# X loaded by quarters, the first two weight units by halves, fewer bias copies, pooling with whole numbers

**Profile.** How to read it: one execution, slowest core, us unless ns; L and a number is a source line. 1 busy time by engine, 2 the same in 40 slices (tenths; PEclk the granted TensorE clock), 3 DMA queues, 4 the chain that set the end, 5 groups by cost and what they waited for, 6 DMA issues and landing times.

```text
span 2113.1 us, 24545 instructions
## 1 busy us (share of the span) xinstructions
PE 2076.8 (98%) x9810; PEld 1722.6 (82%) x9810; DVE 1249.0 (59%) x1616; ACT 1090.4 (52%) x1547; POOL 123.5 (6%) x130
## 2 busy tenths in 40 slices
PE   5999999999999999999999999999999999999998
PEld 4888888888888888888888888878888888878887
DVE  2555666655565556675556655687555555786555
ACT  3444674544464445745445544685444544685443
POOL 1000100000000001000000000060000000160000
PEclk7999999999999999999999999999999999999999
DMA  7655544655555555455555765535555555536553
GB/s 186 203 181 193 181 141 160 197 187 191 180 192 191 180 165 180 144 203 181 179 191 169 248 195 188 179 110 178 191 195 183 194 179 190 176 102 205 184 180 129
DMA packets 105281, 379.44 MB, mean 180 GB/s; under 512 B 12277, under 2 KB 12429, under 8 KB 104912
## 3 DMA queue, kind: packets, MB, share of 16 engines
q1 hardware_dynamic: 102496, 369.07, 53.1%
q0 software_dynamic: 2528, 8.55, 1.6%
q10 hardware_dynamic: 144, 0.26, 0.0%
HBM read 375.20 MB, written 2.63 MB: 179 GB/s over the span
## 4 chain that ended last, share of the span: by engine, by line
PE 94%; DVE 2%; DMA 2%; ACT 1%; issue 1%; POOL 0%; SPq 0%; POOLq 0%; ACTq 0%
PE pb L337 28%; PE pb L339 28%; PE pb L338 28%; PE pb L398 2%; DMA scratch<-scr 2%; DVE scr L1654 1%; PE pb L436 1%; PE pb L362 1%; PE pb L384 1%; PE pb L382 1%; PE pb L383 1%; DVE wlo L1644 1%; PE pb L524 0%; PE pb L497 0%; PE pb L843 0%
## 5 line engine op out<-in xcount | busy, mean ns | idle before, releaser
L1644 DVE TENSOR_TENSOR wlo<-raw,whi 128x1024 fp32r<-128x1024 f32 (+1 forms) x704 | 841.6, 1222 | 247.6 <-ACT whi L1039 243.1
L1039 ACT ACTIVATE whi<-raw 128x1024 fp32r<-128x1024 f32 (+1 forms) x704 | 716.8, 1050 | 289.1 <-PE pb L339 245.9
L337 PE MATMUL pb<-whi,XTh 128*128 128x512 f32 (+2 forms) x1904 | 748.6, 393 | 9.6 <-DVE wlo L1644 9.6
L339 PE MATMUL pb<-whi,XTl 128*128 128x512 f32 (+2 forms) x1904 | 737.4, 387 | 0.0
L338 PE MATMUL pb<-wlo,XTh 128*128 128x512 f32 (+2 forms) x1904 | 736.6, 387 | 0.0
L337 PEld LDWEIGHTS pb<-whi,XTh 128*128 128x128 f32 x1904 | 358.9, 189 | 82.5 <-DVE wlo L1644 11.2
L339 PEld LDWEIGHTS pb<-whi,XTl 128*128 128x128 f32 x1904 | 358.6, 188 | 74.2
L338 PEld LDWEIGHTS pb<-wlo,XTh 128*128 128x128 f32 x1904 | 359.2, 189 | 69.1
L337 PE MATMUL pb<-whi,HTh 128*128 128x512 f32 x816 | 320.0, 392 | 1.0 <-DVE HTl L1654 1.0
L339 PE MATMUL pb<-whi,HTl 128*128 128x512 f32 x816 | 317.8, 390 | 0.0
L338 PE MATMUL pb<-wlo,HTh 128*128 128x512 f32 x816 | 317.6, 389 | 0.0
(11 more groups left out here) (208 smaller groups left out, 1045.9 us busy)
## 6 DMA issues: line engine op xcount, KB each, us to landing
raw<-in_W SPq DMA_DIRECT2D x696, 512.0 KB, 4.3
raw<-in_W SPq DMA_DIRECT2D x8, 264.0 KB, 2.9
scratch<-scr POOLq DMA_DIRECT2D x1, 1536.0 KB, 34.4
scr<-in_bc POOLq DMA_DIRECT2D x2, 640.0 KB, 5.4
X<-in_x SPq DMA_DIRECT2D x2, 512.0 KB, 6.2
scr<-scratch POOLq DMA_DIRECT2D x1, 1024.0 KB, 6.5
scr<-mrow POOLq DMA_DIRECT2D x2, 512.0 KB, 4.2
scr<-in_slope POOLq DMA_DIRECT2D x1, 1024.0 KB, 9.2
```

Of the source, the lines that this page charges most:

```text
L337: pe.matmul(o, ah, bh, start=begin and i == 0, stop=False)
L339: ins = pe.matmul(o, al, bh, start=False, stop=end and done)
L1039: return act.activation(o, i, ACT.Copy, scale=scale)
L1644: dve.tensor_tensor(wlo[u % W_SLOTS][:, 0:c], raw[u % RAW_SLOTS][:, 0:c], whi[u % W_SLOTS][:, 0:c].bitcast(F32), ALU.subtract).then_inc(*u ...
```

**Starting point.**

| what | value |
|---|---|
| median of 3 runs | 2114.55 us (2113.46 to 2116.86) |
| the profiled execution, its time | 2114.95 us |
| its span | 2113.1 us |
| PE busy | 2076.8 us (98%) |
| DVE busy | 1249.0 us (59%) |
| ACT busy | 1090.4 us (52%) |
| DMA, mean | 180 GB/s |
| chain of waits, PE's share | 94% |
| chain of waits, store to `scratch` | 2% |
| `whi` of the first unit starts | 8.83 us |

**Computes.**

```python
x = x + 0.5 * swiglu_ffn(rmsnorm(x, ffn1_norm[i]), ffn1_wi[i], ffn1_wo[i])
...
def multiscale_pool(u, w_grp, scale):
    ...
    for g, w in enumerate(POOL_WINDOWS):          # 2, 4, 8, 16
        sl = slice(g * POOL_GROUP_DIM, (g + 1) * POOL_GROUP_DIM)
        lo = jnp.clip(t - w // 2, 0, S_)
        hi = jnp.clip(t + w // 2, 0, S_)
        csg = cs[..., sl]                         # running sums over the rows
        win_sum = jnp.take(csg, hi, axis=1) - jnp.take(csg, lo, axis=1)
        cnt = (hi - lo).astype(jnp.float32)[None, :, None]
        outs.append(win_sum / cnt - uf[..., sl])
    d = jnp.stack(outs, axis=2)
    y = jnp.einsum("bsgc,gcd->bsgd", d, w_grp.astype(jnp.float32)).reshape(B_, S_, D_POOL)
    return (y * scale.astype(jnp.float32)).astype(u.dtype)
```

**Change tried.**

- X comes as two quarters and a half, and the first two weight units as halves of 512 columns, in the order quarter, two halves, quarter, two halves, half of X, unit 2. `ident` and `gcol` move to ScalarE's queue.
- The first two units are multiplied half by half, each half needing one chunk of 128 columns of X. Chunks 2 and 3 are turned between unit 0 and unit 1, chunks 4 to 7 between unit 1 and unit 2 (before: 0 to 3 ahead of all, 4 to 7 after unit 0). The squares of X follow the first four splits.
- TensorE multiplies zeros, 8 times ahead of the first turns and 5 times after them, instead of 20 turns of `ident`.
- The product of the bias rows moves to the second group; the store to `scratch` has 17 copies of each row instead of 128, its eight loads follow one another, and both stand behind the first norm's root in GpSimd's list.
- Pooling: the window matrix holds whole numbers, fp32r, and multiplies the high and the low part of the values; VectorE multiplies the sum by 1/count (`rn`) as it leaves the bank. The products with the groups' weights come out turned, so four turns per layer go. Their number falls from 8 to 4 per layer, 64x64 to 64x256.
- The orders of TensorE's, ScalarE's and VectorE's lists in that mixer change in places.

```diff
+            def first_unit(u, jobs):
+
+                if u:
+                    for c in (2, 3):
+                        turn_x(0, c)
+                h, l = whi[u], wlo[u]
+                for half in range(2):
+                    c = 2 * u + half
+                    w.wait_ge(*at("lo", u, "a") if half == 0 else at("lo", u))
+                    w.wait_ge(*at("xl", 0, c))
+                    bh, bl = h[:, half * 512:half * 512 + 512], l[:, half * 512:half * 512 + 512]
+                    for t, bank, _, _ in jobs:
+                        o = pb[bank][:, :]
+                        ah, al = XTh[:, c, t * P:(t + 1) * P], XTl[:, c, t * P:(t + 1) * P]
+                        pe.matmul(o, ah, bh, start=c == 0, stop=False)
+                        pe.matmul(o, ah, bl, start=False, stop=False)
+                        ins = pe.matmul(o, al, bh, start=False, stop=False)
+                ins.then_inc(*up("used", u))
...
+                        if (n, g) == (0, 1):
+                            w.wait_ge(*at("rb1"))
+                            w.wait_ge(*at("rb"))
+                            w.wait_ge(*at("onehot"))
+                            fill(0)
+                            pe.matmul(pb[0][0:8, 0:384], rbT, onehot, start=True, stop=True).then_inc(*up("brow"))
+                            empties[0] = ("brow_out",)
...
-                            if i == 1 and g == 0:
+                            if i == (1 if n else 2) and g == 0:
                                 rest(n)
+                            if u < 2:
+                                first_unit(u, jobs)
+                                u += 1
...
-                def pooled(g0, b):
+                def pooled(j, b):
+
                     for t in range(2):
-                        w.wait_ge(*at("up", i, t))
+                        w.wait_ge(*at("upl", i, t))
                     w.wait_ge(*at("Pg"))
                     fill(b)
-                    for g in (g0, g0 + 1):
+                    for g in (2 * j, 2 * j + 1):
                         for c in range(2):
-                            ins = pe.matmul(pb[b][0:64, (g - g0) * S:(g - g0 + 1) * S], up2[:, c, g * 64:(g + 1) * 64],
-                                            Pg[:, g, c, :], start=c == 0, stop=c == 1)
-                    ins.then_inc(*up("pool_p", i, g0))
-                    empties[b] = ("dT", i, g0)
+                            for part in (uph, upl):
+                                ins = pe.matmul(pb[b][0:64, (g % 2) * S:(g % 2 + 1) * S], part[:, c, g * 64:(g + 1) * 64],
+                                                Pg[:, g, c, :], start=c == 0 and part is uph,
+                                                stop=c == 1 and part is upl)
+                    ins.then_inc(*up("pool_p", i, j))
+                    empties[b] = ("dT", i, j)
 
                 def pool_groups(b):
-                    w.wait_ge(*at("dT", i, 0))
-                    w.wait_ge(*at("dT", i, 2))
+                    for j in range(2):
+                        w.wait_ge(*at("dT", i, j))
                     w.wait_ge(*at("wg", i))
                     fill(b)
-                    for t in range(2):
-                        for g in range(4):
-                            ins = pe.matmul(pb[b][:, t * S + g * 64:t * S + (g + 1) * 64],
-                                            dT[0:64, g, t * P:(t + 1) * P], wg[0:64, g, :], start=True, stop=True)
+                    for g in range(4):
+                        ins = pe.matmul(pb[b][64 * (g % 2):64 * (g % 2) + 64, (g // 2) * S:(g // 2 + 1) * S],
+                                        wg[0:64, g, :], dT[:, g // 2, g % 2, :], start=True, stop=True)
                     ins.then_inc(*up("pool_p", i, "y"))
-                    empties[b] = ("pool_y", i)
+                    empties[b] = [("pool_l", i, c) for c in range(2)]
...
+            def warm_up(k):
+
+                zero = sbuf_s[:, 0, 0, 0:P]
+                for _ in range(WARM_UP[k]):
+                    pe.matmul(pb[7][:, 0:P], zero, zero, start=True, stop=True)
+
+            w.wait_ge(*at("cold"))
+            warm_up(0)
             w.wait_ge(*at("ident"))
-            for k in range(FIRST_TURNS):
-                pe.transpose(pb[7][:, 0:P], ident[:, :], ident[:, :])
-            for c in range(4):
+            for c in range(2):
                 turn_x(0, c)
-            w.wait_ge(*at("rb1"))
-            w.wait_ge(*at("rb"))
-            w.wait_ge(*at("onehot"))
-            pe.matmul(pb[0][0:8, 0:384], rbT, onehot, start=True, stop=True).then_inc(*up("brow"))
-            empties[0] = ("brow_out",)
+            warm_up(1)
...
+            act.dma_start(ident[:, :], d["ident"]).then_inc(*landed("ident"))
+            act.dma_start(gcol[:, :], d["gcol"]).then_inc(*landed("gcol"))
             w.wait_ge(*at("half"))
             act.activation(warm[:, :], cst[:, 0:1], ACT.Silu).then_inc(*up("warm"))
-            high_x(0, 0)
-            high_x(0, 1)
-            split(0)
-            high_x(0, 2)
-            high_x(0, 3)
+            for c in range(4):
+                high_x(0, c)
+                split_half(c // 2, c % 2)
+            for c in (4, 5):
+                high_x(0, c)
+            split(2)
+            for c in (6, 7):
+                high_x(0, c)
+            split(3)
+            for t in range(2):
+                square_x(0, t)
             for s, (kind, layer, n, m, u0) in enumerate(stages):
                 if kind == "ffn":
...
+                def up_low(t):
+                    w.wait_ge(*at("uph", i, t))
+                    axpy(upl[:, t, :], pb[2 + t][:, 0:256], r_of(n)[:, t:t + 1], uph[:, t, :].bitcast(F32), ALU.mult,
+                         ALU.subtract).then_inc(*up("upl", i, t))
+
+                def pool_mean(j, b):
+                    w.wait_ge(*at("pool_p", i, j))
+                    w.wait_ge(*at("rn", i))
+                    dve.tensor_tensor(dT[:, j, :, :].rearrange("p g t -> p (g t)"), pb[b][0:64, :], rn[:, j, :],
+                                      ALU.mult).then_inc(*up("dT", i, j))
...
+            def bias_in():
+                w.wait_ge(*at("brow_out"))
+                load("bias_rows", d["scratch"], bias_row.unsqueeze(1).to_broadcast([8, 17, 384]))
+                for a in range(8):
+                    if a:
+                        w.wait_ge(*at("bias", a - 1))
+                    else:
+                        w.wait_ge(*at("bias_rows"))
+                    load("bias", bias[16 * a:16 * a + 16, :, :], skew[a], a)
+
+            done = one("cold")
+            pool.memset(sbuf_s[:, 0, 0, 0:P], 0.0).then_inc(*done)
...
-            w.wait_ge(*at("xin1"))
+            w.wait_ge(*at("xin2"))
             load("hcol", hcol[:, :], d["hcol"])
             load("cmask", cmask, d["cmask"])
-            w.wait_ge(*at("brow_out"))
-            load("bias_rows", d["scratch"], bias_row.unsqueeze(1).to_broadcast([8, P, 384]))
-            w.wait_ge(*at("bias_rows"))
-            load("bias", bias, skew)
             for s, (kind, layer, n, m, u0) in enumerate(stages):
...
                     norm_root(n)
+                    if n == 0:
+                        bias_in()
...
         def sync(sp, w):
-            sp.dma_start(ident[:, :], d["ident"]).then_inc(*landed("ident"))
-            sp.dma_start(X[:, :, 0:512], d["x"][:, :, 0:512]).then_inc(*landed("xin0"))
-            sp.dma_start(gcol[:, :], d["gcol"]).then_inc(*landed("gcol"))
-            for u in range(n_units):
-                if u == 1:
-                    sp.dma_start(X[:, :, 512:1024], d["x"][:, :, 512:1024]).then_inc(*landed("xin1"))
+            for u in range(2):
+                c = 256 * u
+                sp.dma_start(X[:, :, c:c + 256], d["x"][:, :, c:c + 256]).then_inc(*landed(f"xin{u}"))
+                for half in range(2):
+                    cut = slice(half * 512, half * 512 + 512)
+                    sp.dma_start(raw[u][:, cut], d["W"][u, :, cut]).then_inc(*landed(f"half_in{2 * u + half}"))
+            sp.dma_start(X[:, :, 512:1024], d["x"][:, :, 512:1024]).then_inc(*landed("xin2"))
+            for u in range(2, n_units):
...
+    rn = np.zeros((64, 2, 2 * S), f)
     for g, w in enumerate((2, 4, 8, 16)):
         for t in range(S):
             lo, hi = max(t - w // 2, 0), min(t + w // 2, S)
-            Pg[g, lo:hi, t] = f(1.0) / f(hi - lo)
-            Pg[g, t, t] -= f(1.0)
+            Pg[g, lo:hi, t] = 1.0
+            Pg[g, t, t] -= f(hi - lo)
+            rn[:, g // 2, (g % 2) * S + t] = f(1.0) / f(hi - lo)
...
-    d["scratch"] = nc.dram_tensor("scratch", (8, P, 384), F32, kind="Internal").ap()
+    d["scratch"] = nc.dram_tensor("scratch", (8, 17, 384), F32, kind="Internal").ap()
```

More of the change, by code:

```diff
@@ L39 @@
 LAST = 14
-FIRST_TURNS = 20
+WARM_UP = (8, 5)
 TAP_SLOTS = 8
@@ L75 @@
     "memory": "rec_v hA Wt",
-    "maps": "map_v rec2_v diff yn",
+    "maps": "map_v rec2_v diff yn dT",
     "roots": "r post_r r11 key_r q_r hA_r q2_r k2_r y_r conv_r",
```

(157 more changed lines are left out.)

214 lines of the change are left out of this document (93 added, 121 removed), and 2 rows, old and new, of the table SHARED.

**Predicted.** The prediction took TensorE to bound the kernel, with its idle time nearly all that can be won. Its sum was 2114.6 - 21 - 1.5 - 5, about 2087 us, range 2079 to 2097.

**Effect.** Change in run time: -1.1%.

The changed kernel takes 2093.29 us (median of 4 runs, 2090.54 to 2095.38) against 2114.47 us before: a ratio of 0.9893 (0.9881 to 0.9906), 21.2 us less. The profiled execution took 2091.30 us, its span is 2089.4 us.

What follows compares the result with a forecast made beforehand.

Steps and rivals of the forecast that it cites:

- the bias store: Start of the kernel: 17 copies instead of 128, with the norm's root ahead of them, give about 21 us back.
- the earlier start: Start: smaller pieces begin the first product near 7.5 us instead of 11.20; net gain 1 to 2 us, 1.5 summed.
- the pooling: Mixer: whole-number pooling takes 3.7 us against 7.7, turns that go save about 1 us; gain 5 us.
- both stops at the start: TensorE stands still 6.87 us on a weight split and 11.75 us on the first hidden group, both from the bias store.
- 64 matmuls of 0.23 us in 36 us: TensorE from 24 to 60 us: 14.7 us of work, so 21.3 us lost, lower clock after the two stops included.
- the strongest way to end slower: Eight chained gathers still stall the weights and TensorE waits for VectorE in the mixer: about 2121 us; slower had chance 0.02.
- two stops of 1.6 and 2.5 us: Start, at the turns of chunks 2 to 7 between units: each needs a copy and a split before TensorE goes on.
- The lower clock: Start: the two stops of 1.6 and 2.5 us at the turns may lower TensorE's clock; no size given.
- the waiting that came back: Pooling mixer: VectorE's added work may take some of the 5 us back; no size given.

**Why the range held and two of the three terms missed.**

The prediction was 2087 us (2079 to 2097); 2093.29 were measured. It named three terms: 21 us from the bias store, 1 to 2 us from the earlier start, 5 us from the pooling. In the traces they are +21.8, -0.8 and +2.8 us. The range held since the first term is by far the largest and came out; the other two, 6.5 us in the sum, gave 2.0. These figures are leads: how much earlier than in the kernel before TensorE starts the same product of weights.

**The bias store: right in size, and the main cause.** It was said that both stops at the start hang on the store of 128 copies, and that 17 copies with the norm's root ahead of them give back 21 us. With the bias part alone put into the kernel before (17 copies, eight chained loads, both behind the root, and the product of the bias rows in the second group), the time was 2093.83 us, a ratio of 0.9894, against 0.9893 for the whole change, and TensorE was 21.82 us ahead once the first block ran steadily. With all of the change but the bias part the ratio was 0.9988. What was counted from the profile (64 matmuls of 0.23 us in 36 us) gave the size. One row was misread on the way: the 114 GB/s from 24 to 36 us are those of all queues, the store's among them; the queue of the weights moved 0.78 MB in these 12 us, 65 GB/s, so the weights were held up more than was said. The prediction took fewer copies and the new order as one remedy; the runs show that they are one only together. With the 128 copies and their one load merely moved behind the root the lead was 8.93 us, since the store starved the weights later instead; with 17 copies and eight chained loads at the old place ahead of the root it was -0.40, since the loads kept the root at 48.94 us. The chained loads, feared as the strongest way to end slower, stop nothing behind the root: with the bias part alone TensorE didn't stop between 11.14 and 90 us, and the last of them landed at 84.93.

**The earlier start: wrong in sign.** It was said that the first product starts near 7.5 us, that two stops of 1.6 and 2.5 us follow behind the turns of X, and that 1 to 2 us remain. The product started at 7.09 and the stops were 1.59 and 2.48. The step that failed is the balance, and it fails on the prediction's own figures: 3.7 us earlier less 4.1 us of stops is -0.4 us, yet 1.5 us went into the sum as a gain, and no row stands for the difference. In the traces the first product is 4.11 us ahead and the 37th 0.91 behind. The stops take 4.07 us of these 5.02, and the turns of chunks 2 and 3, which moved from ahead of the first product to between units, 0.6 (9.95 to 10.55 us). The lower clock, which the prediction named and left out of the sum, is not what differs: neighbouring matmuls start 0.43 us apart for a while in both kernels, before (first fence) after a stop of 2.30 us and now (second fence) after the one of 2.48.

```profile
12.22 0.63 PE L339 MATMUL pb<-whi,XTl 128*128 128x512 f32 x1
12.65 0.63 PE L337 MATMUL pb<-whi,XTh 128*128 128x512 f32 x1
```

```profile
19.53 0.63 PE L346 MATMUL pb<-whi,XTl 128*128 128x512 f32 x1
19.96 0.63 PE L344 MATMUL pb<-whi,XTh 128*128 128x512 f32 x1
```

The seven steps from 11.20 to 14.22 us took 3.02 us before, those from 18.51 to 21.64 take 3.13 now, 1.4 and 1.5 us more than at full rate. The smaller pieces cost 0.84 us beside the bias part alone (20.98 against 21.82), and 1.61 in a second trace of the changed kernel (20.21). That the turns' place was the reason was shown by turning X one step earlier, in one run: stops of 0.19 and 1.09 us, no lower clock, 24.87 us ahead.

**A cost that the prediction missed.** The product of the bias rows stood in a wait before and stands between two groups now, where it delays the next product by 0.83 us: the starts at 25.29 and 26.35 us lie 1.06 apart instead of 0.23. The run with the bias part alone pays the same 0.83.

**The pooling: too large by 2 us.** The prediction set 3.7 us, counted from start to start, against 7.7 us of busy time. Counted from start to start on both sides, in both mixers, the products with the window matrix fell from 7.4 to 4.5 us, less than it said; those with the groups' weights, which it left as they were, from 3.5 to 2.0; the turns from 12.0 to 10.6. That is 5.7 us saved. The step that failed is the waiting that came back, which it named and put at nothing in the sum. The waits of TensorE in the first of the two mixers of the changed kernel (total, times, longest):

```profile
PE pb L473 <- DVE scr L1699: 1.6, 1, 1.6
PE pb L874 <- DVE st L2324: 0.9, 1, 0.9
PE pb L344 <- DVE wlo L1685: 0.4, 1, 0.4
PE pb L927 <- DVE scr L2396: 0.4, 1, 0.4
PE pb L344 <- DVE scr L1699: 0.3, 1, 0.3
PE pb L874 <- ACT scr L1073: 0.2, 1, 0.2
```

They add up to 3.8 us, against 2.5 in the same mixer before; the second has 3.8 against 2.5 too. VectorE is what nearly all of them wait for. The mixers give 1.59 and 1.25 us, 2.84 instead of 5; with X turned one step earlier and the same mixers they gave 2.97. That VectorE's added work and its new order make these waits was read from the trace and not tried.

**Traces and medians.** The profiled execution is 23.65 us shorter than that of before, the median 21.2, since the runs of the changed kernel spread from 2090.54 to 2095.38 us and the profiled one lies low among them.

The Trainium skill ("FP8 and Floating Point Precision", TensorE Precision Notes) says that a true fp32 product takes four passes through the array. The traces agree nearly: the 16 fp32 products of 256 columns started 0.44 us apart within a group, and those in fp32r, which the kernel makes twice as many of, start 0.12 us apart.

**What to carry to other kernels.**

A transfer that no engine needs soon can set the start of a kernel in two ways at once, by the transfers that it slows and by the list that waits behind it; take both away, since here either alone brought 8.93 or -0.40 us and both 21.82. Loading the first pieces smaller paid here only when the engines that turn and split them had them a step ahead of the product: the same pieces cost 0.84 us or gained about 3, by the place of the turns alone. Before a gain goes into a sum, set its parts against each other: 3.7 us earlier and 4.1 us of stops stood side by side here and were booked as a gain. Where products get cheaper on the engine that bounds, look at which engine prepares their inputs and empties their banks, as the waits in the two mixers, 7.6 us instead of 5.0, took back nearly half of the 5.7 that the cheaper products and turns saved.

**What the runs showed of the hardware.**

**The same stop lowers the clock in one execution and not in another.** In the run with the bias part alone put into the kernel before, TensorE waits for VectorE in the second stack's mixer as it does before (2.05 us there, 2.08 us before). Its timeline at that place, and the window around it with the granted clock third from the end:

```profile
1369.42 0.65 PE L444 MATMUL pb<-ident,scr 128*128 128x128 f32 x4 [2.05 <-DVE scr L1657]
```

```profile
1365.00:1380.00 15.00, 12.78 (x77) 10.98 (x76) 14.34 (x22) 10.02 (x17) 10.92 (x8) 0.89 0.26 92
1836.00:1851.00 15.00, 12.76 (x77) 11.23 (x76) 14.44 (x22) 9.85 (x18) 10.85 (x9) 0.89 0.29 103
```

Over the same stretch of work, 1386 to 1401 us, the trace of before has a clock of 1.00. TensorE fell to the lower of its two levels, 1.2 GHz, for a part of the 15 us, and the lead shrank by 1.4 and 1.5 us in the two mixers. It shrank by 1.5 and 1.4 us there too with the 128 copies merely moved behind the root, and not at all with 17 copies ahead of it, all with the same mixer code. So stops near 2 us make a kernel's time uncertain by some 3 us here.

**A store held up the weights while the DMA engines were 62% busy on average.** With the 128 copies moved behind the norm's root, between 22 and 55 us, the store's queue used 41.2% and the weights' queue 21.3% of the 16 engines, and the three weight units of 512 KB issued between 22 and 28 us took 20 to 28 us to land, where the median of the changed kernel is 4.3. The Trainium skill ("DMA: Bandwidth & Descriptors", Why a DMA increments its semaphore by 16 and not by 1) says that a transfer is spread over the largest number of engines up to 16 that divides its slowest dimension on both sides, which would be 8 for the 8 bias rows. By that, as an estimate, 41.2% of 16 engines are 82% of 8, and with the weights' 21.3% those 8 are full while the others have the weights alone. The packets in the trace agree: at 581 of 600 instants from 24 to 54 us the store has 8 packets or fewer under way. But no run here spread the store otherwise, so that this is why the weights were held up stays open.
